# Second mixer: inner and z products in three fp32r passes, with x parked in DRAM

### What does this kernel compute?

```python
def _mamba2_mixer(h, w_in, conv_w, conv_b, dt_bias, a_log, d_skip, norm_g, w_out):
    proj = h @ w_in
    z, xbc, dt = jnp.split(proj, [SSM_INNER, SSM_INNER + SSM_CONV_DIM], axis=-1)
    xbc = jax.nn.silu(_causal_depthwise_conv(xbc, conv_w, conv_b))
    ...
    y = lax.map(lambda args: _ssd_chunked(*args), ...)
    y = (y + xs * d_skip[:, None]).reshape(bsz, s, SSM_INNER)
    g = (y * jax.nn.silu(z)).reshape(bsz, s, SSM_GROUPS, SSM_INNER // SSM_GROUPS)
    g = g * lax.rsqrt(jnp.mean(g * g, axis=-1, keepdims=True) + NORM_EPS)
    return (g.reshape(bsz, s, SSM_INNER) * norm_g) @ w_out
```

### Which lines change?

The inner and z products become ten pieces per group in one pipeline. For each piece ScalarE rounds the weights to fp32r (high), VectorE subtracts to get the rest (low), and TensorE makes three passes. The input h is split in the same way, once, in the dt stage; its high part takes the place of x in SBUF, which is stored to DRAM ahead of that. The z pieces are put through Silu and transposed on TensorE into token rows. The output product stays in fp32; it adds into tiles of x that are loaded from and stored to DRAM, and in the last group into x itself, loaded back. The transposes and output product of a chunk follow directly after the C-B product of the next chunk. The squares of the next norm are made in the last group.

```diff
+            hhi = nc.alloc_sbuf_tensor_at("ssm_h_high", [P, KD, SEQ], f32r, offset=x_base)[:, :, :]
+            hlo, _ = place("ssm_h_low", LO, (KD, SEQ), f32r)
...
                 def _(sp):
+                    sp.dma_start(parked_t, x[:, :, :]).then_inc(parked, 16)
                     sp.dma_start(wdt.rearrange("p k n -> p (k n)"), ins["ssm_dt"]).then_inc(wdt_loaded, 16)
...
+                    act.wait_ge(parked, 16)
+                    for k in range(KD):
+                        nc.scalar.copy(hhi[:, k], hT[:, k]).then_inc(h_hi, 1)
...
+                    for k in range(KD):
+                        dve.wait_ge(h_hi, k + 1)
+                        v.tensor_tensor(hlo[:, k], hT[:, k], hhi[:, k].bitcast(f32), ALU.subtract)
...
-                    def conv_product(g, c):
+                    def piece_product(g, c):
...
-                                last = nc.tensor.matmul(ps[:, (c % 2) * 2 + h], w[:, k], hT[:, k, h * HALF:(h + 1) * HALF], start=(k == 0), stop=(k == KD - 1))
+                                last = three_passes(ps[:, s_ * 2 + h], wh[s_][:, k], wl[s_][:, k], hhi[:, k, n_], hlo[:, k, n_], k == 0, k == KD - 1)
...
-                        for c in range(1, CTG):
-                            conv_product(g, c)
-                            if c <= GT + 1:
-                                conv_turn(c - 1)
+                        for c in range(1, NPC):
+                            piece_product(g, c)
+                            if c - 1 in TURNS:
+                                piece_turn(c - 1)
+                        piece_turn(NPC - 1)
...
-                        def z_product(c, a):
...
                         for c in range(NCH):
-                            if c:
-                                cb_product(c)
-                            z_product(c, 0)
-                            if c == 0:
-                                cb_product(c)
-                            z_product(c, 1)
+                            cb_product(c)
                             if c:
                                 for a in range(TPC):
+                                    out_turn(c - 1, a)
+                                for a in range(TPC):
                                     out_product(c - 1, a)
...
                         if more:
-                            pe.wait_ge(z_out, (g + 1) * CPG)
                             pe.wait_ge(cb_out, (g + 1) * NCH)
-                            conv_product(g + 1, 0)
+                            piece_product(g + 1, 0)
...
                         for c in range(NCH):
-                            decays(c, 0)
-                            silu_z(c, 0)
-                            decays(c, 1)
-                            decays(c, 2)
                             if c:
                                 evac_gT(c - 1, 0)
                                 evac_gT(c - 1, 1)
-                            silu_z(c, 1)
-                            decays(c, 3)
+                            for b in range(NBAT):
+                                decays(c, b)
+                            if more and c == NCH - 1:
+                                high(g + 1, 0)
...
+                        for c in range(1, NCH):
+                            load_rbc(g, c)
+                            if more:
+                                for a in range(TPC):
+                                    t = (c - 1) * TPC + a
+                                    store_tile(g, t)
+                                    load_tile(g, t + 2)
...
-                norm_phase(layer, 1, True, squared=layer == 0)
+                norm_phase(layer, 1, True, squared=True)
```

More of the change, by code:

```diff
@@ L1796, in ssm_phase @@
             NBAT = HPG // HB
+            NPC = CTG + GT
+            TURNS = [c for c in range(NPC) if c != GT + 1]
+            NTU = len(TURNS)
+            ALL = WORK + HTW
             at = base
[L1798 to L1801, removed]
-            cv_at = at
-            cv, at = view(at, (2, SEQ))
-            BT, at = view(at, (SEQ,))
-            CTt, at = view(at, (SEQ,))
@@ L1817, in ssm_phase @@
[L1817 to L1823, removed]
+            xr, at = view(at, (2, D))
+            tq, at = view(at, (GW,))
+            cbt, at = view(at, (LC,))
+            assert at <= LO
+            at = LO + KD * SEQ
+            BT, at = view(at, (SEQ,), ALL)
+            CTt, at = view(at, (SEQ,), ALL)
@@ new lines, in ssm_phase @@
+            xs, at = view(at, (NT, GW), ALL)
+            Btok, at = view(at, (NT, P), ALL)
+            zs, at = view(at, (NT, GW), ALL)
+            state, at = view(at, (GW,), ALL)
+            ow_at = at
+            ow, at = view(at, (GT, D), ALL)
+            wh1, p_at = place("piece1_high", ow_at, (KD, P), f32r)
+            wl1, p_at = place("piece1_low", p_at, (KD, P), f32r)
+            wr1, at = view(at, (KD, P), ALL)
+            wr0, at = view(at, (KD, P), ALL)
+            wh0, at = place("piece0_high", at, (KD, P), f32r)
@@ new lines, in ssm_phase @@
+            xd_at = at
+            wl0, at = place("piece0_low", at, (KD, P), f32r)
+            xdec, _ = view(xd_at, (TPC, GW), ALL)
+            wr, wh, wl = (wr0, wr1), (wh0, wh1), (wl0, wl1)
+            raw, at = view(at, (2, SEQ + SCONV), ALL)
+            inner = [raw[:, s_, SCONV - 1:SCONV - 1 + SEQ] for s_ in range(2)]
+            xdt, y = (inner[s_].rearrange("p (a n) -> p a n", n=GW) for s_ in range(2))
+            cv_at = at
+            cv, at = view(at, (2, SEQ), ALL)
+            rbc, at = view(at, (HPG, CHUNK), ALL)
@@ L1824, in ssm_phase @@
+            mt01, at = view(at, (2, HB, LC), ALL)
+            gT0, at = view(at, (GT, P), ALL)
+            assert NBAT == 4 and 2 * HB * LC + GT * P <= 2 * SEQ
+            mt23, g_at = view(cv_at, (2, HB, LC), ALL)
+            gT1, _ = view(g_at, (GT, P), ALL)
+            mt = [mt01[:, 0], mt01[:, 1], mt23[:, 0], mt23[:, 1]]
             gT, g_bank = (gT0, gT1), (5, 4)
@@ L1844, in ssm_phase, with groups @@
             o_read, o_out = sem("out_product_read"), sem("x_updated")
+            x_in, x_stored = [sem("x_tile0_loaded"), sem("x_tile1_loaded")], [sem("x_tile0_stored"), sem("x_tile1_stored")]
+            x_back, x_sq = [sem("x_back0"), sem("x_back1")], sem("x_squared")
             chain = sem("ssd_chain")
             CPG = NCH * TPC
+            LAST = SSM_G - 1
+            def groups(eng, body):
+                with eng.Fori(0, LAST) as g:
+                    body(g, True)
+                body(LAST, False)
             with nc.Block() as block:
@@ L1849, in _, with load_piece @@
                 def _(sp):
[L1850 to L1862, removed]
+                    def load_piece(g, c):
+                        if type(g) is not int or g > 0 or c >= 2:
+                            sp.wait_ge(w_lo, g * NPC + c - 1)
+                        if c < CTG:
+                            sp.dma_start(wr[c % 2], ins["ssm_xbc"][bass.ds(g * CTG + c, 1)].rearrange("c p (k n) -> p (c k) n", n=P)).then_inc(w_loaded[c % 2], 16)
+                        else:
+                            z = c - CTG
+                            sp.dma_start(wr[c % 2], ins["ssm_z"][bass.ds(g, 1)].rearrange("c p (k n) -> p (c k) n", n=GW)[:, :, z * P:(z + 1) * P]).then_inc(w_loaded[c % 2], 16)
@@ new lines, in load_rbc, with load_tile @@
+                    def load_rbc(g, c):
+                        sp.wait_ge(diff, (g * NCH + c + 1) * NBAT)
+                        sp.dma_start(rbc, acs_rows[bass.ds(g * HPG, HPG), c * CHUNK:(c + 1) * CHUNK].unsqueeze(0).to_broadcast([P, HPG, CHUNK])).then_inc(rb_loaded, 16)
+                    def load_tile(g, t):
+                        sp.wait_ge(x_stored[t % 2], (g * (NT // 2) + t // 2) * 16 + 16)
+                        sp.dma_start(xr[:, t % 2], x_parked[t * P:(t + 1) * P, :]).then_inc(x_in[t % 2], 16)
@@ new lines, in store_tile, with group @@
+                    def store_tile(g, t):
+                        sp.wait_ge(o_out, (g * CPG + t + 1) * 2)
+                        sp.dma_start(x_parked[t * P:(t + 1) * P, :], xr[:, t % 2]).then_inc(x_stored[t % 2], 16)
+                    for s_ in range(2):
+                        sp.sem_inc(x_stored[s_], 16)
+                    load_piece(0, 0)
+                    load_piece(0, 1)
+                    def group(g, more):
+                        load_rbc(g, 0)
+                        for c in range(2, NPC):
+                            load_piece(g, c)
+                        if more:
+                            load_piece(g + 1, 0)
+                            load_piece(g + 1, 1)
+                        sp.wait_ge(w_used, (g + 1) * NPC)
+                        sp.dma_start(ow.rearrange("p k n -> p (k n)"), ins["ssm_out"][bass.ds(g, 1)].rearrange("c p n -> p (c n)")).then_inc(w_o, 16)
+                        if more:
+                            load_tile(g, 0)
+                            load_tile(g, 1)
+                        else:
+                            for s_ in range(2):
```

(141 more changed lines are left out.)

60 lines of the change are left out of this document (24 added, 36 removed).

### Where does the old version spend its time?

The page is one execution under the profiler, slowest core; times in us unless marked ns, Lnnn a source line. Parts: engine busy times, 40 slices in busy tenths (PEclk is TensorE's granted clock), DMA queues, the critical chain, the costliest instruction groups (busy, mean ns, idle before and its releaser), DMA issues. The chain is left out here.

```text
span 3131.2 us, 39247 instructions
## 1 busy us (share of the span) xinstructions
PE 2594.7 (83%) x12942; PEld 1877.8 (60%) x12943; DVE 1728.5 (55%) x1877; ACT 1183.3 (38%) x1546; POOL 945.0 (30%) x736
## 2 busy tenths in 40 slices
PE   2599838889589889946999999999999859988872
PEld 1379726657378788835455445445455448887772
DVE  6488865545575665552345345345345453556676
ACT  0421133341365554532134144144133333555663
POOL 0132059963032222230044044044035001232333
PEclk9899969999699999965999999999999879999996
DMA  9411013350475666550211211111111043557676
GB/s 396 152 40 44 10 37 107 119 178 30 175 281 209 239 263 241 201 215 19 93 27 54 67 27 54 47 39 50 55 37 27 34 179 137 214 197 298 262 291 226
DMA packets 96046, 420.66 MB, mean 134 GB/s; under 512 B 10560, under 2 KB 27456, under 8 KB 67808
## 3 DMA queue, kind: packets, MB, share of 16 engines
q1 hardware_dynamic: 77088, 343.17, 30.4%
q0 software_dynamic: 18880, 76.55, 6.8%
HBM read 379.19 MB, written 48.89 MB: 137 GB/s over the span
## 5 line engine op out<-in xcount | busy, mean ns | idle before, releaser
L194 PE MATMUL ps<-w_low,x_high 128*128 128x256 f32 x1504 | 439.2, 292 | 18.9 <-DVE x_low L835 17.9
L195 PE MATMUL ps<-w_high,x_low 128*128 128x256 f32 x1504 | 429.2, 285 | 0.0
L196 PE MATMUL ps<-w_high,x_high 128*128 128x256 f32 x1504 | 428.7, 285 | 0.0
L825 DVE TENSOR_TENSOR w_low<-w_raw,w_high 128x2048 fp32r<-128x2048 f32 x160 | 407.8, 2576 | 26.0 <-ACT w_high L771 24.3
L771 ACT CAST w_high<-w_raw 128x2048 fp32r<-128x2048 f32 x184 | 347.9, 1907 | 128.5 <-DMA w_raw<-in_experts 127.6
L1879 PE MATMUL ps<-work 128*128 128x512 f32 x768 | 335.5, 595 | 13.0 <-DMA work<-in_ssm_xbc 9.4
L2018 POOL TENSOR_SCALAR work<-work,small 128x256 f32<-128x256 f32 x128 | 167.2, 1306 | 496.9 <-DMA work<-acs_rows 264.3
L194 PEld LDWEIGHTS ps<-w_low,x_high 128*128 128x128 f32 x1504 | 291.8, 194 | 36.7 <-issue 31.4
L195 PEld LDWEIGHTS ps<-w_high,x_low 128*128 128x128 f32 x1504 | 292.2, 194 | 0.4
L196 PEld LDWEIGHTS ps<-w_high,x_high 128*128 128x128 f32 x1504 | 292.0, 194 | 0.0
L1879 PEld LDWEIGHTS ps<-work 128*128 128x128 f32 x768 | 144.8, 191 | 189.4 <-issue 179.6
(11 more groups left out here) (401 smaller groups left out, 5202.4 us busy)
## 6 DMA issues: line engine op xcount, KB each, us to landing
w_raw<-in_experts SPq DMA_DIRECT2D x192, 1024.0 KB, 6.1
work<-in_ada_w SPq DMA_DIRECT2D x6, 4096.0 KB, 18.8
work<-in_ada_w SPq DMA_DIRECT2D x96, 256.0 KB, 2.7
yrows<-work POOLq DMA_DIRECT2D x47, 512.0 KB, 3.0
work<-acs_rows SPq DMA_DIRECT2D x16, 1024.0 KB, 8.6
work<-in_ssm_xbc SPq DMA_DIRECT2D x24, 512.0 KB, 3.6
work<-in_hy_in SPq DMA_DIRECT2D x10, 1024.0 KB, 4.8
hrows<-work SPq DMA_DIRECT2D x4, 2048.0 KB, 6.9
```

What stands on the lines that cost most here:

```text
L194: nc.tensor.matmul(out_, lh, rl, start=start, stop=False)
L195: nc.tensor.matmul(out_, ll, rh, start=False, stop=False)
L196: return nc.tensor.matmul(out_, lh, rh, start=False, stop=stop)
L825: nc.vector.tensor_tensor(wlo[:, q], raw[:, slot[q]], whi[:, q].bitcast(f32), ALU.subtract).then_inc(lo_done, 1)
```

### What were the times without the change?

| | |
|---|---|
| median of three executions | 3141.37 us (3130.53 to 3143.41) |
| the profiled execution | 3132.95 us, span 3131.2 us |
| TensorE (PE) busy in the span | 2594.7 us, 83% |
| VectorE, ScalarE, GpSimd busy | 55%, 38%, 30% |
| PE busy from 1719 to 1941 us, a stretch within the second mixer | 215.50 of 222.00 us, clock 0.99 |
| issues of the first two piece loads of the four groups | at 1482.98, 1658.89, 1902.55 and 2150.11 us |
| dt products (128 of 128x32 in fp32) | 27.5 us |
| store of 2 MB of rows to DRAM, issue to landing | 6.9 us |

### Did it help?

Change in run time: +2.2%.

| | before | after |
|---|---|---|
| median | 3138.47 us (3130.53 to 3143.41, 4 executions) | 3206.63 us (3197.53 to 3209.32, 4 executions) |
| ratio to before | | 1.0215, 95% interval 1.0183 to 1.0246 |
| span of the profiled execution | 3131.2 us | 3207.1 us |
| start of the dt products | 1425.93 | 1446.24 |
| dt products to first piece product | 60.6 us | 63.1 us |

The change costs 68 us. In the two profiled executions the four groups cost 49 us more, the stage ahead of them 13 us more, of which 10 are a wait that lies in the start time, and the next norm comes 7 us sooner. The 10 us of the start time that are left and the 11 us of the rest lie in code that the change does not touch.

A forecast was written before the change was run, and what follows sets the result against it. TensorE was taken as the limit in the second mixer, busy 215.50 of 222 us. The terms, -8 + 10 - 6 + 13 us, gave about 3150 us, 8 times in 10 between 3085 and 3205.

The forecast's parts named there:

- the likeliest case, slower: Whole kernel: slower by over 0.5%, chance 0.43, against 0.26 for within 0.5% and 0.31 for faster.
- The gain of the passes: TensorE in the groups: ten pieces with transposes near 118 us a group against 145 before, a gain of 27.
- The waits in the chunks: TensorE waits for VectorE's norm and ScalarE's copy: 8 us waiting, 2 slow clock for each of three chunks a group.
- The end of a group: At each group's end the next piece's split waits for the last output product: 4 us.
- The losses of the kernel before: Waits and slow clock already in the old groups: perhaps 15 us a group, set against some 40 new.
- Before the first y_diag: TensorE ahead of a group's first y_diag, which has no filler either: 6 us lost.
- The store of x ahead of the dt weights: Ahead of the groups, the store of x holds back the dt weights and the split: 10 us more.
- The squares: Five squares taken out of the norm give back about 6 us.
- Loads of the decay rows behind the stores: Decay row loads, queued behind x tiles' stores, may cost another 10 to 15 us in all.

### Why was the prediction wrong?

The forecast was 3150 us with 3205 as its upper end, and the kernel took 3206.63 us. The direction of the likeliest case, slower, was right; it gave 9 us of loss, on the 3141.37 us known then, where 68 came. That the result lies 1.6 us outside the range, and not inside, is also chance: in unchanged code behind the mixer this trace is 5 to 13 us longer than those of the six other kernels. The forecast of the four groups missed by 57 us all the same.

**The main cause.** TensorE, which worked almost without a pause before, stood idle 134.0 us in the four groups instead of 33.0, and behind the waits its work ran at half clock for 3 to 7 us, which cost 57 us instead of 14. These 144 us outweigh the 96 us of work that the three passes save, so the groups took 1039.7 us instead of 991.0. With five products that nothing reads put into the waits for the norm the groups became 19.0 us shorter and the kernel 24, though it did more work. With fp32 products in place of the three passes it took 3307 us, in one execution. So the passes save 100 us, and the new order with its splits and its traffic costs 168.

**The gain of the passes, 27 us a group: nearly held, 24.** From the start of a piece to the start of what follows it on TensorE are 11.0 us, where it was 13.7. The forecast added up durations of products that overlap, and so took the six pieces and the z products before as 145 us a group; from start to start they are 142. By the full-clock work of the groups the gain is 96 us and not 108. Putting the fp32 product back cost 100 us for 40 pieces, 2.5 each.

**The waits in the chunks, 8 us idle and 2 us of slow clock each: held.** Without the z products between y_diag and the transposes, TensorE stood still 4.3 to 6.3 us for the norm and up to 1 us for ScalarE's copy. Then the transposes took 2.0 to 2.4 us instead of 1.04, and the output product 15.6 to 16.5 instead of 14.0 in the first three groups. All such places together, 13 as the last group has a fourth, cost 81 us of idle time and 39 of slow clock, so 120 us; 120 were forecast for 12. That the sum is met so exactly is luck, as the split was 6 and 3 us and not 8 and 2. The granted clock was 0.50 for the first 6.7 us of work behind a pause of 5.7 us, and 1.00 after that. By the Trainium skill, page "TensorE: Matmul & The Clock Gate", section "Part 1: The HAM clock gate (the "warmup" mystery)", an array that was idle has to warm up again at the lower clock; the trace agrees. The filled waits show it from the other side: where less than a microsecond at a time stayed unfilled, in the first chunks of the first three groups, the clock stayed at 1.00.

**The end of a group, 4 us: this step failed.** It was counted as ScalarE rounding and VectorE subtracting behind the last output product, and where no jump lies between them, ahead of the last group, it was 4.1 us. At the two turns of the loop it was 16.1 and 16.5 us, with about 1.5 us lost to the slow clock behind each. VectorE had nothing left to wait for 10.4 us before it began. With VectorE's loop written out the waits were 5.9 us each, and the kernel took 3185.31 us. With the 1 MB load of decay rows moved away from the turn they were 9.5 and 10.1 us. So VectorE comes late round its jump, and later when that load moves at the same time. The kernel before had 5.95 us of the same at its turn, in which TensorE had a product to do that did not depend on VectorE; the split made it depend. The Trainium skill, page "Runtime: NRT & Kernel Launch", section "Instruction fetch mechanics", says that a taken branch to a target outside the pages held makes the engine wait for a DMA fetch of it. The traces agree: at each turn an 8 KB packet of instructions starts 1.7 us ahead of VectorE's first subtraction, 2.1 us ahead of its first instruction in the kernel before, and with the loop written out that queue has no packet there. The three group ends together cost 37 us of idle time and 5 of slow clock, where 16 were forecast.

**The losses of the kernel before, 15 us a group: this step was off too.** They were taken off the new losses as if they had been there. In all four groups they were 33.0 us of idle time and 14 of slow clock, so 12 a group and 47 instead of 60. The wait of 3.88 us from which they were judged comes once a group, in one chunk, at 3.9 to 5.8 us; of the other chunks one has 1.0 us and two have none.

**Before the first y_diag, 6 us a group: nearly held.** Two short waits there, 0.8 and 2.8 to 3.3 us, cost 16 us over the four groups, and 12 us of slow clock followed, 5 of them in y_diag of the first group alone.

The forecast had the four groups 8 us shorter, and in the traces they are 49 us longer. Of these 57 us the group ends are 25, the losses before 13, the gain of the passes 12, and the places before the first y_diag 5; 2 are left for the slow start of the first piece and for rounding.

**The store of x ahead of the dt weights, 10 us: held.** The store of 4 MB landed 12.0 us after its issue and the weights behind it after 11.9 us, instead of 2.0. The dt products waited 13.56 us instead of 3.3, and with the weights loaded first 3.47 us. **The squares, 6 us: held**, 14.0 us before and 7.4 after. **Loads of the decay rows behind the stores, 10 to 15 us: not found as a term.** GpSimd waited for them, but TensorE hardly did: its waits for VectorE's adds are 2.2 us in all, and grow to 7.6 us when the products that apply the state are moved into the waits for the norm.

**What stays open.** About 21 us of the 76 between the two profiled executions, 10 ahead of the dt products and 11 behind the mixer, lie in unchanged code. Of the 10, 6 lie ahead of the norm and 4 in the norm, part of which ran at the lower clock. In the six other kernels of this study the part behind the mixer took 637.7 to 645.6 us, and the norm's first transpose came between 1413.4 and 1421.7 us. No run tells what sets that. Nor was the second chain of a chunk taken apart further. Why the instructions arrive so much later while the decay rows load was not tried beyond moving that load.

### What carries over to other kernels?

Before work is moved off a stage, ask what waits it had been filling: here 55 us of z products a group moved into a cheaper form elsewhere, and the chain of VectorE and ScalarE that they had covered came into the open. The pauses of TensorE seen here, of 3.9 us and more, cost their own length and 1.4 to 3.5 us of slow clock behind them, so a wait is better filled than left, and a faster product is worth less than its count. Where a new dependence crosses the head of a hardware loop, look at what the engines do at the turn: a late return that was free becomes part of the path. And add up losses over all groups: one group gives 38.5 us of waits, and the mean of the four is 33.5.

### What did the runs show that was not expected?

VectorE's first instruction behind the loop's jump came 13.4 and 13.7 us after its last, 6.8 and 7.3 us with one 1 MB load less at that time, and 3.1 us with no jump, then behind ScalarE's rounding. ScalarE, in the same loop and at the same time, was back 0.7 us after VectorE's last instruction.

Two waits of 0.8 and 3.2 us with little work between them let the clock fall for y_diag in some groups and not in others of the same execution: its 48 small products took 10.34 us in the first group of the changed kernel and 5.47 us in the second, with the same waits ahead of them to 0.1 us. That moves a group by 5 us from one time to the next, as much as some of the terms above.
